# Adding the residual of four layer norms in TensorE's output bank

## The edit

A constant `scaled` = `ALPHA` times the identity (fp32, 128x128) is made once by ScalarE. For the four layer norms, each of the four output banks gets a first product `scaled` x `x` in fp32 (128x512), and the output product accumulates onto it. VectorE's statistics and the first norm pass read the bank; the pass that made `ALPHA * x + bank` is gone, and a bank is given free by the first norm pass. The first block's output products (`B_OUT`, and the MLP with m = 0) stay as they were.

```diff
+        scaled = sb("scaled", [P, P])
...
+            nc.scalar.activation(scaled[:, :], ident, ACT.Copy, scale=ALPHA).then_inc(scaled_done, 1)
...
             def ln_half(n, pb, t, h, s_end):
                 product_wait(pb, t, h, s_end)
-                xs = x[:, t, half(h)]
-                stt(xs, xs, ALPHA, bank(pb + h, t), ALU.mult, ALU.add).then_inc(bank_free[(pb + h) % 2], 1)
-                dve.wait_ge(bank_free[(pb + h) % 2], 2 * ((pb + h) // 2) + t + 1)
-                link(nc.vector.bn_stats(bn[:, t, 6 * h:6 * h + 6], xs))
+                link(nc.vector.bn_stats(bn[:, t, 6 * h:6 * h + 6], bank(pb + h, t)))
-            def ln_end(n, t, between=None):
+            def ln_end(n, pb, t, between=None):
...
                 for j in range(2):
                     xs = x[:, t, half(j)]
-                    link(stt(xs, xs, bn[:, t, 12:13], rows[:, 0, half(j)], ALU.subtract, ALU.mult))
+                    stt(xs, bank(pb + j, t), bn[:, t, 12:13], rows[:, 0, half(j)], ALU.subtract, ALU.mult)\
+                        .then_inc(bank_free[(pb + j) % 2], 1)
                 rstd_wait()
                 for j in range(2):
                     xs = x[:, t, half(j)]
+                    dve.wait_ge(bank_free[(pb + j) % 2], 2 * ((pb + j) // 2) + t + 1)
                     stt(xs, xs, rstd[:, c:c + 1], rows[:, 1, half(j)], ALU.mult, ALU.add).then_inc(src_ready, 1)
...
+            def residual(pb, t, h):
+                pe.wait_ge(scaled_done, 1)
+                mm(bank(pb + h, t), scaled[:, :], x[:, t, 512 * h:512 * (h + 1)], start=True, stop=False)
...
             def out_first(pb, s0, q, hi=None, lo=None):
...
                     if i == 0:
                         bank_wait(pb + h, t)
+                        residual(pb, t, h) if pb != B_OUT else None
                     ins = tile_part(...,
-                                    start=i == 0)
+                                    start=i == 0 and pb == B_OUT)
...
             def down(j, k0, i=None, first=False):
...
                                 if first and f == 0:
                                     bank_wait(pb + h, t)
-                                ins = down_part(j, s, f, t, h, first and f == 0)
+                                    residual(pb, t, h) if m else None
+                                ins = down_part(j, s, f, t, h, first and f == 0 and not m)
```

More of the change, by code:

```diff
@@ L240, in block_program @@
         half_done = sem("half_done")
+        scaled_done = sem("scaled_done")
         prod_done = sem("prod_done")
@@ L1250, in out_norm @@
                 lo_to(s_end[1] + 1)
-                ln_end(n, 0)
+                ln_end(n, pb, 0)
                 ln_half(n, pb, 1, 0, s_end)
@@ L1254, in out_norm @@
                 ln_half(n, pb, 1, 1, s_end)
-                ln_end(n, 1, lambda: quarter_lo(stage, 1))
+                ln_end(n, pb, 1, lambda: quarter_lo(stage, 1))
                 quarter_lo(stage, 2)
@@ L1683, in _ @@
                 lo_to(T_CIN + 3) if t else None
-                ln_end(1, t)
+                ln_end(1, B_MLP1, t)
                 quarter_lo(6, 2 * t)
@@ L1794, in _ @@
                     ln_half(3, B_MLP2, t, h, (T_END, T_END))
-                ln_end(3, t)
+                ln_end(3, B_MLP2, t)
         @block.tensor
```

## The computation

```python
ALPHA = (2 * DEPTH_2) ** 0.25          # DEPTH_2 = 2
def layer_norm(x, g, b):
    mu = mean(x); var = mean(square(x - mu))
    return (x - mu) * rsqrt(var + LN_EPS) * g + b

for i in range(DEPTH_2):
    mix = (nsa_pool_mixer, gla_mixer)[i](x, ...)       # ends in a product with w_out
    x = layer_norm(ALPHA * x + mix, ln1_g[i], ln1_b[i])
    x = layer_norm(ALPHA * x + square(relu(x @ w1)) @ w2, ln2_g[i], ln2_b[i])
```

## The kernel as it stood

| what | value |
|---|---|
| time, median of 3 runs | 992.44 us (990.13 to 1070.23) |
| profiled execution: its time / its span | 993.24 us / 991.3 us |
| granted TensorE clock, mean | 0.988 |
| TensorE matmul busy | 963.0 us (97%) |
| VectorE busy | 675.9 us (68%) |
| ScalarE busy | 464.3 us (47%) |
| GpSimd busy | 55.0 us (6%) |
| chain that ended last, by engine | PE 82%, DVE 10%, ACT 3% |

### One profiled run, no edit

One profiled execution on the slowest core, in us unless ns is written; L12 is line 12 of the kernel. 1 busy time (PEld: TensorE's weight loads), 2 busy tenths in 40 slices (PEclk: granted clock), 3 DMA queues, 4 the chain that ended last, 5 costly groups with the idle time before them and its releaser, 6 DMA issues.

```text
span 991.3 us, 13707 instructions
## 1 busy us (share of the span) xinstructions
PE 963.0 (97%) x4982; PEld 801.5 (81%) x4982; DVE 675.9 (68%) x875; ACT 464.3 (47%) x710; POOL 55.0 (6%) x61
## 2 busy tenths in 40 slices
PE   8999999999999999899899999999999999999997
PEld 7878878888888887877688888886776888888885
DVE  5868798895566576666966655677644886665566
ACT  5467435464445345544344544443652525544450
POOL 3040111200000001000110000001000010000000
PEclk8999999999999999999999999999999999999999
DMA  9979687596556676321375666565353447566541
GB/s 300 343 224 274 200 262 236 202 318 208 196 169 192 203 262 164 128 71 58 107 249 183 192 198 204 169 204 177 108 153 102 140 158 233 172 193 206 192 148 43
DMA packets 110052, 186.91 MB, mean 189 GB/s; under 512 B 8728, under 2 KB 67168, under 8 KB 109984
## 3 DMA queue, kind: packets, MB, share of 16 engines
q1 hardware_dynamic: 104800, 177.33, 55.1%
q0 software_dynamic: 2656, 8.54, 3.2%
q10 hardware_dynamic: 2544, 0.35, 0.2%
HBM read 185.15 MB, written 1.05 MB: 188 GB/s over the span
## 4 chain that ended last, share of the span: by engine, by line
PE 82%; DVE 10%; ACT 3%; issue 2%; DMA 1%; POOL 1%; SPq 0%; DVEq 0%; ACTq 0%
PE AT L1965 16%; PE PJ L1825 15%; PE PJ L1826 14%; PE PJ L1827 14%; PE AT L1969 8%; DVE wlo L1137 2%; PE AT L1811 1%; ACT whi L600 1%; POOL rstd L483 1%; PE AT L1825 1%; PE AT L2246 1%; PE AT L1827 1%; PE AT L1826 1%; PE AT L2076 1%; PE AT L2107 1%
## 5 line engine op out<-in xcount | busy, mean ns | idle before, releaser
L1137 DVE TENSOR_TENSOR wlo<-raw,whi 128x1024 fp32r<-128x1024 f32 x144 | 173.4, 1222 | 49.4 <-ACT whi L600 48.6
L1965 PE MATMUL AT<-hT,whi 128*128 128x512 f32 x720 | 179.5, 391 | 0.0
L1266 DVE TENSOR_TENSOR wlo<-raw,whi 128x1024 fp32r<-128x1024 f32 x144 | 169.7, 1220 | 0.0
L600 ACT ACTIVATE whi<-raw 128x1024 fp32r<-128x1024 f32 x144 | 147.0, 1056 | 38.8 <-DMA raw<-in_w_in_dram 26.8
L1825 PE MATMUL PJ<-whi,uhi 128*128 128x512 f32 x392 | 154.0, 393 | 0.4
L1826 PE MATMUL PJ<-wlo,uhi 128*128 128x512 f32 x392 | 153.0, 390 | 0.0
L1827 PE MATMUL PJ<-whi,ulo 128*128 128x512 f32 x392 | 152.6, 389 | 0.0
L1965 PEld LDWEIGHTS AT<-hT,whi 128*128 128x128 f32 x720 | 131.9, 188 | 25.3
L1825 PE MATMUL PJ<-whi,hT 128*128 128x512 f32 (+1 forms) x360 | 148.3, 412 | 3.8 <-DVE hT L1182 1.5
L1276 DVE TENSOR_TENSOR pr<-AT,pr 128x512 f32<-128x512 f32 x45 | 31.1, 691 | 164.6 <-ACT pr L655 164.6
L1826 PE MATMUL PJ<-wlo,hT 128*128 128x512 f32 (+1 forms) x360 | 141.1, 392 | 0.0
(11 more groups left out here) (332 smaller groups left out, 999.2 us busy)
## 6 DMA issues: line engine op xcount, KB each, us to landing
raw<-in_mlp_w_dram SPq DMA_DIRECT2D x128, 512.0 KB, 4.8
raw<-in_w_in_dram SPq DMA_DIRECT2D x32, 512.0 KB, 6.1
raw<-in_w_ada_dram SPq DMA_DIRECT2D x32, 512.0 KB, 5.5
raw<-in_w_mlp_in_dram SPq DMA_DIRECT2D x32, 512.0 KB, 4.9
raw<-in_w_mlp_out_dram SPq DMA_DIRECT2D x32, 512.0 KB, 4.8
raw<-in_c_w_in_dram SPq DMA_DIRECT2D x24, 512.0 KB, 4.4
raw<-in_w_ada_dram SPq DMA_DIRECT2D x32, 256.0 KB, 6.6
raw<-in_a_w_in_dram SPq DMA_DIRECT2D x12, 512.0 KB, 5.2
```

Source lines behind the costliest of these rows:

```text
L600: nc.scalar.activation(whi[:, s % SPL, :], raw_slot(r), ACT.Copy).then_inc(hi_done, 1)
L1137: tt(wlo[:, n % SPL, :], raw_slot(r), whi[:, n % SPL, :].bitcast(F32), ALU.subtract).then_inc(raw_done, 1)
L1266: tt(wlo[:, s % SPL, :], raw_slot(r), whi[:, s % SPL, :].bitcast(F32), ALU.subtract)\
L1965: mm(out(f), whi[:, s % SPL, c(kk, f)], hT[:, k, :, :].rearrange("p a s -> p (a s)"), start=k == 0, stop=False, skip_group_check=True)
```

## On the chip

Run time went up by 0.63%.

The changed kernel took 997.59 us (median of 5 runs, 996.25 to 998.72) against 991.55 us for the kernel before (five runs, the three from ahead of the prediction among them; one of 1070.23 us was in a slower state and stays out of the ratio). The ratio is 1.0063, with a 95% interval of 1.0047 to 1.0080: 6.0 us slower by the medians, 4.7 to 7.9 us by the interval.

A forecast was written before the change was run, and what follows sets the result against it. The prediction took TensorE to bound the kernel: 992.4 us plus 15.0 us of added products less about 6.2 us back at norms and end gave 1001.2 us. It predicted 1001.0 us, range 995.0 to 1006.0.

The forecast's parts named there:

- TensorE bounds the kernel, and nothing hides the products: At the output products: TensorE, busy 97% of the span, has work queued, so 16 added products lie on the path.
- 0.94 us a product, 15.0 us: At the heads of output products: 16 two-pass fp32 products, priced from the L1916 broadcast products, add 15.0 us.
- 4.0 us of waits of each norm's first transposes for the normalized x come back, since two passes gone cover each: At the four norms, tile 0: two VectorE passes gone, 1.46 us, cover each wait of at most 1.25 us.
- 1.5 us more at tile 1, 0.5 us at each of three norms, since filler products of fixed length stand there: At three norms leading to another product: TensorE runs fillers, loses little idle time, so only 1.5 us returns.
- One pass, 0.73 us, at the end: After the last product: one VectorE pass goes from the end of the kernel, saving 0.73 us.
- The strongest way to end not slower: Norms give back all 11.7 us of VectorE time and four attention-stage products, 3.8 us, hide beside softmax: 991.9 us.
- The total: Whole kernel: 992.4 + 15.0 - 6.2 = 1001.2 us, about 0.9% slower; predicted 1001.0 us, range 995.0 to 1006.0.

The follow-up runs named there:

- second pair: Both kernels, before and changed, run again unchanged, once each: 991.99 us before and 998.28 us changed.

## Looking back

### Why the prediction was right, and where its sizes were off

The main cause of the outcome: 16 residual products in full fp32 add about 14 us to an engine that has no idle time where they stand, and the shorter norms give back about 6 us of TensorE's waiting. From a group of products that both kernels share, 4.9 us ahead of the first residual product, to the end, the change costs 7.8 us (549.67 against 541.83 us; 549.61 against 541.92 us in a second pair). With the products alone that stretch grew by 14.0 us, with the shorter norms alone it shrank by 6.2 us, and the two add up to the 7.8 us. The timed medians say 6.0 us, the interval 4.7 to 7.9 us.

**"TensorE bounds the kernel, and nothing hides the products": right.** With the products alone, thrown away, and the norms as before, the kernel took 1004.78 us against 991.09 us, 13.7 us more, and TensorE's 4.0 us of waiting at the norms stayed 4.0 us.

**"0.94 us a product, 15.0 us": mis-sized by 0.9 us.** The mean came from the busy time of products that stand in pairs, 7.5 us over 8, and such a busy time holds the tail of each pair's last record. Inside a full queue the price is the spacing: 0.88 us, 14.06 us in all. The way to it was right: two records per product in the trace before meant two passes. An fp32r product, of one pass, took 0.23 us at the same place; the count of passes is only a factor of two of the four between them, since each fp32 pass took 0.43 us. With fp32r products (on a tile of weights in place of x) the kernel took 986.68 us, 4.4 us less than before, where the change took 6.0 us more. So the number type of the added product decided the sign.

The Trainium skill, page "TensorE: Matmul & The Clock Gate", section "Back-to-back issue gap", gives 518 cycles at full clock (216 ns) for an isolated matmul of 512 columns, and says that in a stream they follow faster, at about 131 ns. The fp32r products here, in a full queue, follow at 0.23 us, near the first figure and not the second; the fp32 product took 0.88 us.

**"4.0 us of waits of each norm's first transposes for the normalized x come back, since two passes gone cover each": right in size.** 3.7 of 4.0 us did. Three of the four waits were those of the first transposes (1.07, 1.25 and 1.23 us), as forecast; the fourth, 0.45 us, was that of tile 1 (the second 128 rows) at the second norm. Three of the four, and a wait for a weight that comes up in the next point (before):

```profile
489.19 0.66 PE L1811 MATMUL AT<-cst,x 128*128 128x128 f32 x4 [1.07 <-DVE x L1241]
...
681.31 0.50 PE L1825 MATMUL PJ<-whi,hT 128*128 128x512 f32 x1 [0.30 <-DVE wlo L1137]
...
683.85 1.32 PE L1811 MATMUL AT<-cst,x 128*128 128x128 f32 x8 [0.45 <-DVE x L1241]
...
799.75 0.66 PE L1811 MATMUL AT<-cst,x 128*128 128x128 f32 x4 [1.23 <-DVE x L1241]
```

That two passes gone cover each wait failed at the third norm, which kept 0.3 us. There VectorE now waits 0.76 us for the last bank, so not all of the time taken out counts, and as before it does a weight subtraction of 1.22 us between the tile's statistics and their aggregation (after):

```profile
798.71 0.70 DVE L1225 BATCH_NORM_STATS2 bn<-PJ 128x6 f32<-128x512 f32 x1 [0.76 <-PE PJ L1829]
799.44 1.22 DVE L1140 TENSOR_TENSOR wlo<-raw,whi 128x1024 fp32r<-128x1024 f32 x1
800.58 0.20 DVE L1230 BATCH_NORM_AGGREGATE bn<-bn 128x2 f32<-128x12 f32 x1
```

**"1.5 us more at tile 1, 0.5 us at each of three norms, since filler products of fixed length stand there": right in sum, wrong in spread.** By the starts of the same products, 6.27 us came back: 0.98 us at the end and 3.64 us at tile 0's first transposes (1.28, 1.38 and 0.98 us at the three norms), which leaves 1.6 us for tile 1. Starts lose somewhat more than the idle time shows, because a record lasts beyond the start of the next: 1.25 us idle at the second norm was 1.38 us. Most of tile 1's came from the second norm: 0.90 us at its transposes and 0.57 us at a product of the next mixer that had waited for a weight's low part behind VectorE's norm, less 0.22 us by which a product behind them waited longer. The first and the third norm gave 0.2 us each in place of 0.5. That the sum fits is luck.

**"One pass, 0.73 us, at the end": 0.98 us.** The prediction left out that the change also takes away the wait between the two halves of the first norm pass, which is worth the other 0.24 us. That wait went at every norm, so VectorE's work on a tile got shorter by 1.7 us, not by the 1.46 us of two passes. No run took the wait away alone; the kernel before might have had that part of the gain without the added products.

**The strongest way to end not slower (all 11.7 us of VectorE's passes are worth their time, and 3.8 us of products hide in the attention stage): no.** The norms alone, without any product, took 984.49 us, 6.6 us under the 991.09 us of the kernel before, and 6.2 us less in the part of its trace that the change reaches. The four products in the attention stage cost 3.46 us against 3.53 us elsewhere, so hardly anything hid.

**The total: 1001 us forecast, 997.6 us measured, inside the range.** Of the 8.8 us that the sum added (15.0 less 6.2), 7.8 us are found where the change acts (14.06 less 6.27). The gap of 3.6 us between sum and measurement has three parts: 0.9 us by which the median of the kernel before fell when more runs came (992.44 to 991.55 us), 0.9 us of the products' price, and 1.8 us by which the medians are nearer to each other than the traces. The last lies ahead of the place where the change acts. There granted clock and waits of the start-up moved the same product by up to 3 us from execution to execution, and seven runs of the kernel before alone lay between 988.93 and 993.59 us. That is enough for the 1.8 us; whether all of it is chance was not settled.

### What to carry to other kernels

Moving work from an engine with slack to the one that bounds the kernel pays only up to the waits that the second engine has for the first: read those waits (4.0 us here, and the open end) as the gain, not the passes taken out (11.7 us); 6.3 us came back here. Price an added product by the spacing of its like in a full queue, and count its records in a trace first: at 512 columns, fp32 cost 0.88 us and fp32r 0.23 us at the same place. Whether a residual in fp32r would be exact enough was not tried. Where two profiles differ ahead of the place where a change acts, measure from there on.

### What the runs showed of the hardware beyond the expected

- Reading the bank instead of SBUF did not change VectorE's time: statistics over 128x512 took 0.696 us from the bank and 0.694 us from SBUF, the first norm pass 0.741 and 0.747 us. The Trainium skill, page "VectorE: DVE Perf Modes", section "The TRN2 errata — SBUF-src ops pay a fixed extra latency per instruction", gives VectorE a fixed cost of 120 cycles from PSUM and 58 from SBUF in its table. The 65 ns between them (an estimate: 62 cycles at the page's 0.96 GHz) is not seen in these operations.
- The same products from 418 us on ran at half clock (0.52 granted over 7 us, nearly all of it at 1.2 GHz) in one execution of the kernel before and at full clock (1.00, 2.4 GHz) in the next, with the same program. TensorE had been equally busy ahead of them, 5.35 and 5.36 us of 7. The stretch took 3.0 us longer (11.35 against 8.38 us between the same two products), more than some terms of the sum.
- An fp32 product of 128x512 is two records that start 0.43 us apart, and it delayed the product behind it by 0.88 us; an fp32r product of the same size delayed it by 0.23 us.
